# A decoder layer on one core: ScalarE's and VectorE's work in the up-projection put over two chunks, token sums in the mixer formed by GpSimd, three tiles ahead at the end

## The diff under test

Three places are touched.

In the mixer, the saved tile and the sums of tiles no longer come from the transposed rows in PSUM. GpSimd adds the high and the low float16 part of a turned tile (`whole`), for the four saved tiles and for the four later ones, and does all four sums and differences (`diff`). TensorE's next transposes no longer wait for `saved` and `t_diff`. `t_high` on ScalarE and `t_low` on VectorE stand one turn of the loop later, `t_low` behind the turn's last operation, and GpSimd's `deviation` one turn earlier.

In the up-projection, what ScalarE and VectorE do for the gate half of chunk c (its sum, its taps, the samples' taps) stands in the turn of chunk c + 1, behind which the split of the next weights now stands; the split of the down weights for chunk c + 1 stands in the turn of chunk c. The taps of the value half are cut so that the first half of the tokens can go before the second. The load of the down weights is issued ahead of that of the up weights.

At the end, the last group's down-projection starts three token tiles (before: two) on the chunks that are ready, while the last chunk is finished.

```diff
+            RS = SPARE[:, 0, 0:2].rearrange("p s n -> p (s n)")
...
@@ -1447,9 +1448,6 @@
                         pe.wait_ge(h1_ready, BASE + t + 1)
                         if t:
                             pe.wait_ge(lo_ready, BASE + t)
-                            pe.wait_ge(saved, BASE + min(t, HALF))
-                        if t > HALF:
-                            pe.wait_ge(t_diff, BASE + t - HALF)
                         for k in range(KD):
                             mm = nc.tensor.transpose(TB[:, k // 4, (k % 4) * P:(k % 4) * P + n], HRES[:n, t, k * P:(k + 1) * P],
                                                      IDENT[:n, :n])
...
-                    def save(t):
-                        act.wait_ge(wlo, BASE + SAVE_AFTER[t])
-                        act.wait_ge(lo_ready, BASE + t + 1)
-                        nc.scalar.activation(SAVE[t], TB.rearrange("p b n -> p (b n)"), ACT.Copy, scale=S_ACT).then_inc(saved, 1)
-
...
-                        if HALF <= t + 1 < NT:
-                            t_high(t + 1)
+                        if HALF < t:
+                            t_high(t - 1)
                         if t == NT - 1:
...
                     count_from_base(pool, 2)
+                    def whole(dst, t):
+                        pool.wait_ge(lo_ready, BASE + t + 1)
+                        return nc.gpsimd.tensor_tensor(dst.rearrange("p (k n) -> p k n", n=P), HT[:, 0, :, t * P:(t + 1) * P],
+                                                       HT[:, 1, :, t * P:(t + 1) * P], ALU.add)
+
+                    def save(t):
+                        pool.wait_ge(wlo, BASE + SAVE_AFTER[t])
+                        whole(SAVE[t], t).then_inc(saved, 1)
+
                     def diff(t):
-                        pool.wait_ge(t_diff, BASE + t - HALF + 1)
-                        nc.gpsimd.tensor_tensor(TF[:, 2], TF[:, 1], SAVE[t - HALF][:, 0:512], ALU.subtract)
-                        nc.gpsimd.tensor_tensor(TF[:, 3], SAVE[t - HALF][:, 512:D], TF[:, 1], ALU.subtract).then_inc(t_ready, 1)
-
-                    pool.wait_ge(ln_in, BASE + 32)
-                    for t in range(NT + 1):
+                        u = t - HALF
+                        if u:
+                            pool.wait_ge(t_lo, BASE + u)
+                        else:
+                            pool.wait_ge(up_taken, BASE + 1)
+                        whole(RS, t).then_inc(t_half, 1)
+                        pool.wait_ge(saved, BASE + HALF)
+                        pool.wait_ge(t_half, BASE + 2 * u + 1)
+                        nc.gpsimd.tensor_tensor(TF[:, 2], RS[:, 512:D], RS[:, 0:512], ALU.subtract).then_inc(t_half, 1)
+                        nc.gpsimd.tensor_tensor(TF[:, 0], RS[:, 0:512], SAVE[u][:, 0:512], ALU.subtract)
+                        pool.wait_ge(t_half, BASE + 2 * u + 2)
+                        nc.gpsimd.tensor_tensor(TF[:, 1], TF[:, 2], SAVE[u][:, 0:512], ALU.add).then_inc(t_diff, 1)
+                        pool.wait_ge(t_diff, BASE + u + 1)
+                        nc.gpsimd.tensor_tensor(TF[:, 3], SAVE[u][:, 512:D], TF[:, 1], ALU.subtract).then_inc(t_ready, 1)
+
+                    def deviation(t):
                         n, u = rows(t), t % 2
                         pool.wait_ge(var_ready, BASE + t + 1)
                         nc.gpsimd.tensor_tensor(RSTD[:n, u:u + 1], VE[:n, u:u + 1], EPSC[:n, 0:1], ALU.pow).then_inc(rstd_ready, 1)
+
+                    pool.wait_ge(ln_in, BASE + 32)
+                    deviation(0)
+                    for t in range(NT + 1):
+                        n, u = rows(t), t % 2
+                        if t < NT:
+                            deviation(t + 1)
                         pool.wait_ge(gained, BASE + t + 1)
                         nc.gpsimd.tensor_tensor(HRES[:n, t], HRES[:n, t], LNP[:n, 1], ALU.add).then_inc(h1_ready, 1)
                         if t == 3:
@@ -1622,6 +1638,8 @@
                             nc.gpsimd.tensor_tensor(US[:, 1], US[:, 0], UP[:, 0], ALU.subtract).then_inc(up_chain, 1)
                             pool.wait_ge(up_chain, BASE + 2)
                             nc.gpsimd.tensor_tensor(US[:, 3], UP[:, 1], US[:, 1], ALU.subtract).then_inc(up_sums, 1)
+                        if 0 < t <= HALF:
+                            save(t - 1)
                         if t > HALF:
                             diff(t - 1)
 
...
-                    def diff(t):
-                        dve.wait_ge(saved, BASE + HALF)
-                        if t > HALF:
-                            dve.wait_ge(t_lo, BASE + t - HALF)
-                        nc.vector.scalar_tensor_tensor(TF[:, 0], TB[:, 0], S_ACT, SAVE[t - HALF][:, 0:512], ALU.mult,
-                                                       ALU.subtract).then_inc(t_half, 1)
-                        dve.wait_ge(t_half, BASE + t - HALF + 1)
-                        nc.vector.scalar_tensor_tensor(TF[:, 1], TB[:, 1], S_ACT, TF[:, 0], ALU.mult, ALU.subtract).then_inc(t_diff, 1)
...
                     for t in range(NT + 1):
-                        if HALF <= t < NT:
-                            t_low(t)
                         if t < NT:
                             low(t + 1)
-                        if HALF <= t + 1 < NT:
-                            diff(t + 1)
...
-                            nc.vector.scalar_tensor_tensor(UW[:, 0, 1, 3:7], US, S_W, UW[:, 0, 0, 3:7], ALU.mult, ALU.subtract)
+                            nc.vector.scalar_tensor_tensor(UW[:, 0, 1, 3:7], US, S_W, UW[:, 0, 0, 3:7], ALU.mult,
+                                                           ALU.subtract).then_inc(up_taken, 1)
...
                         add(t)
+                        if HALF < t:
+                            t_low(t - 1)
...
                     for c in range(NCH):
+                        if c:
+                            sp.wait_ge(wd_lo, c)
+                        sp.dma_start(SDOWN, w_down[0, c * P:(c + 1) * P]).then_inc(d_in, 16)
                         if c + 1 < NCH:
                             if c:
                                 sp.wait_ge(uw_lo, 2 * c)
@@ -1815,9 +1826,6 @@
                             sp.dma_start(F[:, A11:A12 + 1].rearrange("p s k n -> p (s k) n"), w_up_v[:, :, 0, cols]).then_inc(f_in, 16)
                             sp.dma_start(F[:, A21], w_up_v[:, 0:4, 1, cols]).then_inc(f_in, 16)
                             sp.dma_start(F[:, A22], w_up_v[:, 4:8, 1, cols]).then_inc(f_in, 16)
-                        if c:
-                            sp.wait_ge(wd_lo, c)
-                        sp.dma_start(SDOWN, w_down[0, c * P:(c + 1) * P]).then_inc(d_in, 16)
...
                     def down(g):
                         c, n = GROUPS[g][-1], len(GROUPS[g])
+                        ahead = 3 if g == FINAL else 2
                         pe.wait_ge(lo_ready, c)
                         pe.wait_ge(wd_lo, c)
                         tile_part(0, DB[0], range(n - 1), n)
                         pe.wait_ge(s_done, c)
                         tile_part(1, DB[1], range(n - 1), n)
+                        if ahead == 3:
+                            pe.wait_ge(a_done, c + 1)
+                            pe.wait_ge(s_done, c + 1)
+                            tile_part(2, DB[2], range(n - 1), n)
                         pe.wait_ge(lo_ready, c + 1)
                         pe.wait_ge(wd_lo, c + 1)
-                        for t in range(2):
+                        for t in range(ahead):
                             tile_part(t, DB[t], (n - 1,), n).then_inc(downed, 1)
-                        pe.wait_ge(s_done, c + 1)
-                        tile_part(2, DB[2], range(n), n).then_inc(downed, 1)
+                        if ahead == 2:
+                            tile_part(2, DB[2], range(n), n).then_inc(downed, 1)
...
+                    def down_high(c):
+                        act.wait_ge(d_in, 16 * (c + 1))
+                        if group_of(c):
+                            act.wait_ge(parts_done, group_of(c))
+                        nc.scalar.activation(WD[:, 0, c % SLOTS], SDOWN, ACT.Copy, scale=S_W).then_inc(d_hi, 1)
+
+                    def tap_g(c):
+                        ch = slice(c + NCH, c + NCH + 1)
+                        act.wait_ge(c22_done, c + 1)
+                        act.wait_ge(c21_done, c + 1)
+                        if c:
+                            act.wait_ge(prod_ready, c)
+                        nc.scalar.activation(C[:, 1, 0:SEQ], UC3[:, 1:3].rearrange("p s n -> p (s n)"), ACT.Identity, scale=CWS[:, 2, ch],
+                                             bias=CW[:, 3, ch]).then_inc(first_g, 1)
+
+                    def tap_a(c, half):
+                        ch = slice(c, c + 1)
+                        if half:
+                            act.wait_ge(p3, c + 1)
+                            nc.scalar.activation(C[:, 0, HS:SEQ], X(c), ACT.Identity, scale=CWS[:, 2, ch], bias=CW[:, 3, ch]).then_inc(first_a1, 1)
+                            return
```

(145 more changed lines are left out.)

5 lines of the change are left out of this document (1 added, 4 removed).

## The computation

```python
def conv_ffn(h, prefix, w_up, conv_w, conv_b, w_down):
    T = h.shape[1]
    u = h @ w_up                                            # 1024 -> 2 x 2816
    up = jnp.concatenate([prefix.astype(u.dtype), u], axis=1)
    c = conv_b + sum(conv_w[j] * up[:, j:j + T] for j in range(CONV_W))    # CONV_W = 3
    a, g = jnp.split(c, 2, axis=-1)
    return (a * jax.nn.gelu(g)) @ w_down, up[:, T:]

def channel_and_embed(h, mix, p, prefix, ...):
    h1 = layer_norm(ALPHA * h + mix, ln1_g, ln1_b)
    f, conv_state = conv_ffn(h1, prefix, w_up, conv_w, conv_b, w_down)
    e = jax.nn.sigmoid(h1 @ w_ple_gate) * (p @ w_ple_proj)
    return layer_norm(ALPHA * h1 + f + e, ln2_g, ln2_b), conv_state

# reference: h = layer_norm(x); z = h @ w_in; mix = merge_heads(retention, gate, dilated attention, w_out);
#            channel_and_embed(...), once for the prompt and once for the samples
```

## Baseline

| | us |
|---|---|
| median of 3 runs (lowest, highest) | 1509.16 (1508.36, 1517.0) |
| the profiled execution: its own time, its span | 1518.44, 1516.6 |
| busy in the span: PE, DVE, ACT, POOL | 1373.8, 940.8, 535.9, 410.9 |
| TensorE's mean granted clock, as a share of full speed | 0.97 |
| mixer: first row handed over by GpSimd, last VectorE operation | 646.7, 791.57 |
| mixer: end of the last full token tile's embedding product on PE | 784.67 |
| feed-forward: first matmul | 791.90 |
| PE's idle time in the feed-forward before the 8-column sums (L1896), put down to VectorE's L2150 | 4.5, 15 times |
| VectorE's busy time in the feed-forward's stretch from 830 to 870, PE's in the same | 29.24, 36.12 |

### Its profile

One profiled execution on the slowest core, in us unless ns is written; L12 is line 12 of the kernel. 1 busy time (PEld: TensorE's weight loads), 2 busy tenths in 40 slices (PEclk: granted clock), 3 DMA queues, 4 the chain that ended last, 5 costly groups with the idle time before them and its releaser, 6 DMA issues. The chain is left out here.

```text
span 1516.6 us, 21813 instructions
## 1 busy us (share of the span) xinstructions
PE 1373.8 (91%) x8208; PEld 676.8 (45%) x8208; DVE 940.8 (62%) x1749; ACT 535.9 (35%) x862; POOL 410.9 (27%) x425
## 2 busy tenths in 40 slices
PE   2799999889999879799998899999999989999986
PEld 1455555545555434244433444444444444444432
DVE  8566666736656748576645776157761577615767
ACT  3312122146656721042214544035440354403422
POOL 6301110134243305124413332014320133201226
PEclk9999999989999988899999999999999999999998
DMA  7101101038567758430003221012210122101202
GB/s 230 42 29 57 29 29 33 11 93 154 114 136 154 146 127 257 168 134 8 8 20 91 62 84 42 1 47 79 84 42 0 49 77 84 43 0 44 81 8 112
DMA packets 183735, 114.05 MB, mean 75 GB/s; under 512 B 83551, under 2 KB 168495, under 8 KB 183367
## 3 DMA queue, kind: packets, MB, share of 16 engines
q1 hardware_dynamic: 183631, 112.65, 28.1%
HBM read 83.77 MB, written 10.15 MB: 62 GB/s over the span
## 5 line engine op out<-in xcount | busy, mean ns | idle before, releaser
L1848 PE MATMUL PS<-all_MT,all_WS 128*128 128x512 f16 x1056 | 246.8, 385 | 29.6 <-ACT ffn_UC L2015 28.2
L1905 PE MATMUL PS<-ffn_WD,ffn_HG 128*128 128x512 f16 x1032 | 225.8, 381 | 4.1 <-POOL ffn_HG L2093 4.1
L1848 PE MATMUL PS<-all_HT,all_WS 128*128 128x512 f16 x792 | 187.1, 382 | 2.8 <-PEq L1415 2.8
L477 PE MATMUL PS<-all_WS,all_HT 128*128 128x512 f16 x768 | 173.6, 383 | 4.8 <-SPq L431 4.8
L1848 PEld LDWEIGHTS PS<-all_MT,all_WS 128*128 128x128 f16 x1056 | 103.1, 100 | 157.4 <-ACT ffn_UC L2015 37.1
L1905 PEld LDWEIGHTS PS<-ffn_WD,ffn_HG 128*128 128x128 f16 x1032 | 101.2, 98 | 127.9 <-POOL ffn_HG L2093 4.5
L838 PE MATMUL PS<-all_WS,all_HT 128*128 128x384 f16 x768 | 134.4, 333 | 2.7 <-SPq L731 2.7
L2093 POOL TENSOR_TENSOR ffn_HG<-ffn_C,ffn_HG 128x1032 f16<-128x1032 f32 x22 | 47.3, 2149 | 292.5 <-ACT ffn_HG L2004 292.5
L2137 DVE SCALAR_TENSOR_TENSOR ffn_C<-ffn_UC,all_CWS,ffn_C 128x512 f32<-128x512 f32 (+1 forms) x88 | 106.8, 1214 | 28.6 <-ACT ffn_C L2048 27.1
L1848 PEld LDWEIGHTS PS<-all_HT,all_WS 128*128 128x128 f16 x792 | 75.9, 98 | 96.0 <-issue 7.4
L477 PEld LDWEIGHTS PS<-all_WS,all_HT 128*128 128x128 f16 x768 | 75.7, 99 | 91.1 <-SPq L431 5.2
(11 more groups left out here) (269 smaller groups left out, 2193.3 us busy)
## 6 DMA issues: line engine op xcount, KB each, us to landing
all_WS<-in_w_down SPq DMA_DIRECT2D x22, 512.0 KB, 3.4
ffn_F<-in_w_up SPq DMA_DIRECT2D x21, 512.0 KB, 4.0
ffn_F<-in_w_up SPq DMA_DIRECT2D x42, 256.0 KB, 4.6
all_STG<-in_w_in SPq DMA_DIRECT2D x32, 256.0 KB, 3.4
all_STG<-in_w_in SPq DMA_DIRECT2D x32, 192.0 KB, 3.2
samples_KC<-in_cache_k_win SPq DMA_DIRECT2D x24, 256.0 KB, 3.6
all_HRES<-in_x_prompt SPq DMA_DIRECT2D x8, 512.0 KB, 7.7
out<-attention_QKV SPq DMA_DIRECT2D x64, 64.0 KB, 1.6
```

Of the source, the lines that this page charges most:

```text
L477: mm = nc.tensor.matmul(Z(p, s)[:n], HT[:, a, k, s * P:s * P + n], WS[:, slot, b, k, :], start=(k == 0 and (a, b) == (0, 0)), stop=(k == K ...
L1848: mm = nc.tensor.matmul(out, UW[:, u, a, s, k], rhs(b, k), start=(start and k == ks[0] and (a, b) == (0, 0)), stop=(stop and k == ks[-1] a ...
L1905: mm = nc.tensor.matmul(db[:, half], HG[:, a, l, t * P:(t + 1) * P], WD[:, b, l, half * 512:(half + 1) * 512], start=(l == 0 and (a, b) == ...
```

## Expected

TensorE was taken to bound both stages: mixer stops with lower clock and a later first chunk cost 41.5 us, feed-forward waits and mixer saves give 37. Net +4.5 us, about 1514 us, between 1499 and 1529.

## Measured

The kernel now needs 1.4% more time.

The changed kernel takes 1534.24 us (median of 4 runs, 1530.2 to 1536.24), the kernel before 1511.6 us in the same comparison (4 runs, 1508.36 to 1517.0): a ratio of 1.0143, 95% interval 1.0103 to 1.0182. That is above the range of 1499 to 1529 us.

What follows compares the result with a forecast made beforehand.

Steps and rivals of the forecast that it cites:

- +38 and -33.5 us: Mixer: stops cost 40 us, the lost saves give 2 back; feed-forward: gains 35 us, loses 1.5 in the first chunk.
- The ring: Mixer, behind embeddings 5, 6 and 7: TensorE waits through VectorE's and GpSimd's operations in turn; 13.4 + 14.9 + 9.7 = 38 us lost.
- 2.9 us inside the ring: Mixer, first stop behind embedding 5: GpSimd's deviation and shift together, one term of that stop's 15.4 us.
- the 2 us allowed: Mixer: loss from matmuls at the lower clock, raising the stops' 38 us to 40.
- The feed-forward's gain: Feed-forward: 28.2 us of waits go except 2.2, with 4.1 for the last chunk and 4.5 for the 8-column sums; 35 us gained.
- 35 with slower matmuls: Feed-forward: a gain of 35 us, counting some matmuls at the lower clock behind the removed gaps.
- 1.5 for a later start: Feed-forward, first chunk: ScalarE waits longer for weights, a loss of 1.5 us.
- The fear that VectorE would not keep up: Feed-forward: VectorE has about 18 us of work in a chunk of 20 and keeps up narrowly; the slower case has it miss turns.
- The mixer's forecast gain of 2 us: Mixer: the lost saves give another 2 us.
- The other way that the forecast named: Slower case: GpSimd operations at 2.3 us, longer lower clock, VectorE late; mixer loses 52, feed-forward gains 26, 1534 us; over 1% slower 0.17.

Runs made afterwards that it cites:

- the mended mixer: Changed kernel with the split of a tile's sums at the head of the next turn and GpSimd's deviation in its old place: 1482.08 us, ratio 0.9805.
- the best kernel with either: Mended mixer or old mixer, new feed-forward, old load order, second chunk's weight-sum split behind the first chunk's third-product copy: 1482.39 us (mended mixer), 1482.63 us (old).

## Looking back

### Why the prediction of 1514 us was wrong: one of three stops in the mixer was missed

The main cause of the slower time is the mixer, the stage ahead of the feed-forward, which takes 206.3 us in place of 156.2, while the feed-forward takes 694.3 in place of 724.7. The forecast had these at +38 and -33.5 us, and the outcome is +50.1 and -30.4.

**The ring was right, in kind and size.** The forecast said that GpSimd's differences of one tile would wait for VectorE's split (the low float16 part) of the sums of the tile before. That split had been put behind the addition that waits for the tile's embedding, while TensorE's next transposes wait for a row that GpSimd hands over only behind these differences. It gave stops of 15.4 and 14.9 us, and 16.6 us from the last full embedding to VectorE's last operation; the trace shows 14.96, 14.45 and 17.2. (The terms given for the first stop add up to 15.1, not 15.4, nearer still.) With VectorE's split moved to the head of the next turn and ScalarE's high part to the tail of its own, and no work taken away, the mixer took 40.4 us less (165.9) and the kernel 1496.14 us. With VectorE's split moved only ahead of the addition each stop was 1.3 us shorter.

**The step that failed: the forecast counted GpSimd's deviation as part of 2.9 us inside the ring and did not ask what its new place, one turn ahead, waits for.** GpSimd works through its list in order. The deviation of tile 2 now stands ahead of the shift that hands over the row of tile 1, and tile 2's variance comes behind all ten of VectorE's weight splits. So TensorE stopped for 8.6 us at the second tile, where it had stopped for 1.6, and did the transposes and the gate product behind the stop at a lower clock (1.97 and 12.35 us in place of 1.06 and 10.52). With the deviation in its old place for the first tiles alone the stop was 0.4 us, the mixer took 12.9 us less, 10.9 of them at this tile, and the kernel 1523.79 us. The account closes: up to the embedding ahead of the ring's first stop the forecast had the mixer 2 us ahead of the kernel before, and it was 8.9 us behind, which is 10.9 of the 12.1 us that the mixer's forecast lacked. The other 1.2 lie behind it, in more matmuls at the lower clock than the 2 us allowed. It was there to be read: in the profile before, the second row's gain was ready at 652.7 us and the third tile's variance at 671.2, 18.5 us later.

**The feed-forward's gain was right within 3 us, but by two errors that cancel.** The forecast took away all waits behind ScalarE's first copy of a chunk but the first chunk's, the wait ahead of the 8-column sums and the 4.1 us of the last chunk: 34.6 us, 35 with slower matmuls, less 1.5 for a later start. TensorE's standing still fell by only 21.6 us, and the same matmuls took 8.8 us less, where the forecast had left 0.4 for the clock. Behind three of the waits of 2 us before, 12 matmuls had taken 4.45 us in place of 2.76, and behind the last chunk's 4.1 us 36 had taken 9.63 in place of 7.93. Two of the waits were off. The first chunk stops for 6.6 us in the changed kernel, 5.6 to 8.4 in other runs of this feed-forward, in place of 2.2 and 1.3 before: ScalarE stands in its list at GpSimd's weight sums when the third product's copy is due, and the down weights are loaded ahead of the weights that these sums need. With the loads in the old order the stop was 4.9 us in place of 8.3, but the kernel was no faster. And three tiles ahead at the end gain nothing: with two tiles the feed-forward took 694.5 us, because VectorE's additions are then waited for less. The fear that VectorE would not keep up was unfounded: in three chunks of the changed kernel it was busy 16.8 to 18.8 us of 19.3 to 21.1, as narrow as forecast, and behind the first chunk TensorE's waits for a copy are 5.3 us in all, the longest 1.8.

**That the one operation ahead of the copy was not what held the feed-forward back** is shown: in the old kernel the operation of 1.47 us ahead of the copy, moved behind it, cut that wait from 28.2 to 3.5 us and left the kernel at 1513.1 us, the same as before. The waits went to the next copies. What gave the gain is the new order as a whole, less the load order and the third tile, which measured nothing; whether one part of it would do is not shown.

**The mixer's forecast gain of 2 us** by sums formed on GpSimd was there and was mostly lost again. With every stop mended the second tile no longer waited 1.55 us for ScalarE's copy of a saved tile, and at the sixth tile's embedding the mended mixer stood 1.6 us ahead of the old one (in the best kernel with either). At the last tiles TensorE then waited 3.2 us for GpSimd's row, in place of 2.0, and in one run 1.4 more. The stage took 155.2 to 155.7 us with the new order and 155.1 to 156.2 with the old one, and the best kernels of the two kinds 1482.39 and 1482.63 us.

**The other way that the forecast named gave 1534 us, and 1534.24 was measured; that is luck.** It had the mixer lose 52 us because GpSimd's 512-wide operations in the ring would take 2.3 us each, and the feed-forward gain 26 because VectorE would miss its turn. In both long stops these operations took 1.26 us each, the stops were shorter than forecast, and VectorE kept its turn. Only the longer stay at the lower clock was partly so. What both ways lacked is the second tile's stop.

The rest of the 20 us between 1514 and 1534.24, 5 us behind the 15.2 in the two stages, are the baseline, forecast from 1509.16 where the comparison had 1511.6, and the scatter of the runs. What stays open: the stages ahead of the mixer, which nothing touched, ended between 627.8 and 636.1 us in the profiled executions. That can account for much of the scatter of single runs, and no experiment here asked where it comes from.

### What to carry to other kernels

When work moves to another engine or another turn, ask of every operation behind it in that engine's list: what does the moved one wait for now, and who waits for those behind it? A ring (TensorE waits for GpSimd, GpSimd for VectorE, VectorE for TensorE's last product) costs the sum of its operations in each turn, here 15 of the turn's 31 us, in which only one of the three engines works at a time. An operation put early "to be on time" can be the one that blocks. And a wait taken away by moving one operation may come back at the next use: judge a new order by the stage's time, not by the wait that it removes.

### What the runs showed of the hardware

TensorE's clock behind a stop. Behind 14.96 us of standing still, eight transposes took 1.97 us in place of 1.04 to 1.09, and 48 matmuls 12.50 us in place of 10.52. The granted clock was 0.50 of full speed, the lower level of 1.2 GHz, from the first transpose (766.9) to 770.5 us, and 0.90 on average from 770.6 to 781; about 3 us were lost in all. The loss does not follow the stop's length alone: a stop of 8.6 us cost nearly the same (1.97 and 12.35 us), one of 13.7 us less (1.97 and 11.28 us), and another of 14.96 us, in the kernel with the deviation back in its place, still less (1.97 and 11.16 us). Short stops go either way. Behind 2.0 to 2.2 us of waiting 12 matmuls took 4.2 to 4.45 us in place of 2.76 in the kernel before and in two others, and behind 2.24 us in another kernel 2.76. Even the same first product of the feed-forward, behind the same 2.8 to 3.0 us of idleness, took 2.75 us in two of the kernels and 4.1 to 5.3 in others, so by estimate stage times carry an uncertainty of some 2.5 us from this alone. The Trainium skill, "TensorE: Matmul & The Clock Gate", section "What's actually happening", says that the clock is gated by how busy the array has been and has only these two levels; the traces agree, with 0.50 behind the long stops and 1.00 in stretches without one.

GpSimd beside VectorE. With VectorE's addition of two operands in SBUF, the core's working memory, running beside it, GpSimd's 512-wide difference took 2.06 us in place of 1.26, and that addition 2.11 in place of 1.22 (in the kernel with VectorE's split ahead of the addition). The Trainium skill, "GPSIMD Engine Reference", section "Key points", says that GpSimd shares its SBUF interfaces with VectorE and collides with VectorE's instructions that have two SBUF inputs; the traces agree. In the ring's two stops this cost nothing (1.26 us each), since only one of the two was ever at work there.
